# A streaming conv encoder on eight cores: fp32 weights split into two fp16 parts for nearly three quarters of the tiles

## The chip, the cores and the metric

The kernel runs on the 8 cores of one Trainium2 chip. The cores do not talk to each other: each computes its own share of the frames and reads all weights itself. The metric is the device time in microseconds of the slowest core. Before the change it was 245.15 us, the median of 3 runs (244.35 to 247.29).

## The reference

One layer of a chunk-causal encoder over 1024 prompt frames and 64 sample frames, D = 1024, in fp32. Cut to what matters:

```python
h = rms_norm(x, norm1_g)
a_val, a_gate, b_g, c_g, b_val, gates = split(h @ w_in)     # 512 each, gates 2 x 1024
u, new_a = causal_dwconv(a_val * sigmoid(a_gate), st_a, dw_a)      # 31 taps, 512 channels
y_a = silu(layer_norm(u + b_dw_a, ln_a_g, ln_a_b)) @ w_a_out
v, new_b = causal_dwconv(c_g * b_val, st_b, dw_b)                  # 3 taps
y_b = (b_g * v) @ w_b_out
g_a, g_b = split(sigmoid(gates + b_gate))
x = x + (g_a * y_a + g_b * y_b) @ w_o
h = rms_norm(x, norm2_g)
f_gate, f_val = split(h @ w_up)                                    # 2816 each
f_gate, new_f = causal_dwconv(f_gate, st_f, dw_f)                  # 3 taps
x = x + (silu(f_gate) * f_val) @ w_down
y = rms_norm(x, final_g)
```

The outputs are y for both groups and the last rows of the three convs.

## The kernel before

Each core has 136 output frames in two segments (72 and 64), plus the 32 frames of history that the convs need. Activations lie with channels on the 128 partitions and frames along the free dimension, so a tile of activations is 128 x 138 (140 or 168 with history). A **tile** of weights is 128 x 128 fp32. A **unit** is one output tile: 8 weight tiles (4 for `w_a_out` and `w_b_out`, 22 for `w_down`) summed in one of six PSUM banks. The units in the order of TensorE: AG, AV (gate and value of mixer A, 4 each), then for four j BC, BV, BG (mixer B), GB (its 8 merge gates), YB (8), GA (8), YA (8), WO (8), then for 22 f FG, FV (gate and value of the feed-forward), DN (8). That makes 944 weight tiles, 62 MB, and each core reads each of them once, in 59 chunks of 16 tiles (1 MB), on the queue of SyncE, into a ring of 8 chunks, `w_ring`. A slot is refilled when its units are done or, for split tiles, when their low parts are made.

A **whole** unit multiplies the fp32 tiles as they are (L529). A **split** unit (480 tiles: four GA, all WO, the FV from f = 4, eight of the FG, DN) works on a **piece** of 8 tiles, 128 x 1024. ScalarE rounds it times 256 to fp32r (`w_hi`, L751), and VectorE makes the rest in fp16 (`w_lo`, L1038, in two halves of 512 columns). TensorE multiplies `w_hi` with 276 columns, the activation's rounded part and its rest side by side (L546), and `w_lo` with an fp16 copy of it (L556). Main and second result lie side by side in the bank, and are added while the bank is emptied: ScalarE copies the second one out, and VectorE or GpSimd adds.

All order is written by hand, one instruction stream for each engine, with semaphores between them; an engine takes its instructions strictly in order. VectorE's order is the one that the prediction speaks of: after the root of x four times the GLU (L951 to L967), then 93 taps of the 31-tap conv (L980, L984; channel tiles 0 to 2), with the blocks of mixer B between them (L1002 to L1018). The fourth channel tile is done by ScalarE (product, L719) and GpSimd (sum, L452). Then YB, the LayerNorm chain (L1069 to L1091), YA, WO, the root of x2, and the loop over f: history into `f_gate` (L1179), three taps (L1193, L1197), the value (L1155), and beside them the halves of the pieces for f + 3. `SPLIT_BESIDE` (L161) says which pieces stand beside which f. In the loop GpSimd multiplies value and silu, keeps the state, makes the fp16 copy and the rest of the activation.

## Time and profile before

| | |
|---|---|
| median of 3 runs | 245.15 us |
| the profiled execution | 244.67 us, span of its slowest core 243.1 us (the eight cores: 240.3 to 243.1) |
| TensorE matmul / weight load | 223.6 / 216.9 us busy (92% / 89% of the span), 1924 each |
| VectorE | 190.4 us (78%), 557 instructions |
| ScalarE | 129.4 us (53%), 324 |
| GpSimd | 84.8 us (35%), 188 |
| DMA | 64.06 MB, 264 GB/s over the span |
| chain that ended last | TensorE 52%, VectorE 20%, issue 15%, ScalarE 4%, DMA 4% |
| mean granted clock, all cores | 0.958 to 0.971 |

"Busy" is the time in which an engine has an instruction under way. Neighbouring instructions of one engine overlap a little, so a row's duration is longer than the distance from one start to the next. An fp32 matmul has two records in the trace, every other one has one. A granted clock of 1.0 is 2.4 GHz, 0.5 is 1.2 GHz.

### The profile page before, as it was taken

Reading aid. Unit: us, or ns where it says so; the run is one execution under the profiler, and the core shown is the slowest. Engines: PE = TensorE matmul, PEld = TensorE weight load, DVE = VectorE, ACT = ScalarE, POOL = GpSimd, SP = SyncE. Lnnn points to the kernel's source line nnn. Section 1 sums busy time; section 2 is a strip of 40 time slices with the busy share of each in tenths; the row PEclk is TensorE's granted clock in tenths of the full one; section 3 lists DMA queues with packets and bytes.
Section 4 is the critical chain, followed back from the end, with each engine's and each line's share of the span. In section 5 each row is a group of like instructions: output and inputs, shape, how many; then the busy total and the mean of one; then the engine's idle time right before and its main releaser. Section 6 shows DMA issues by size and latency. Waiting matters only on the chain.

```text
span 243.1 us, 6825 instructions; the slowest of 8 cores (240.3 to 243.1 us)
## 1 busy us (share of the span) xinstructions
PE 223.6 (92%) x1924; PEld 216.9 (89%) x1924; DVE 190.4 (78%) x557; ACT 129.4 (53%) x324; POOL 84.8 (35%) x188
## 2 busy tenths in 40 slices
PE   6499999999995999999999999999999979999870
PEld 5299999999995999999999999999999968999860
DVE  1222689999999649888678999999999978984944
ACT  3100113568470149756647766567774669793830
POOL 2001601775300010000046776677666770121231
PEclk9659999999999799999999999999999997999997
DMA  5999999999999498899978999999999996991002
GB/s 102 226 327 325 342 332 330 341 321 336 325 340 329 181 274 266 311 276 283 307 278 280 295 313 325 341 325 332 305 328 309 298 326 258 242 15 3 4 0 93
DMA packets 12516, 64.06 MB, mean 264 GB/s; under 512 B 3648, under 2 KB 4416, under 8 KB 5056
## 3 DMA queue, kind: packets, MB, share of 16 engines
q1 hardware_dynamic: 12192, 63.49, 85.9%
q8 instruction: 16, 0.26, 0.6%
q14 instruction: 20, 0.16, 0.4%
q10 hardware_dynamic: 288, 0.15, 0.2%
HBM read 62.89 MB, written 0.74 MB: 262 GB/s over the span
## 4 chain that ended last, share of the span: by engine, by line
PE 52%; DVE 20%; issue 15%; ACT 4%; DMA 4%; another core or an unknown queue 2%; DVEq 1%; SPq 1%; ACTq 0%; POOL 0%; POOLq 0%
PE banks L529 24%; PE banks L546 18%; PE banks L556 8%; DVE sums L984 6%; DVE w_lo L1038 4%; DMA x<-x_t 4%; ACT w_hi L751 2%; DVE conv_b L991 2%; DVE sums L1197 1%; DVE sums L1193 1%; DVE gate_rs L954 1%; DVE conv_b L988 1%; ACT gate_sig L710 1%; DVE merged L1254 1%
## 5 line engine op out<-in xcount | busy, mean ns | idle before, releaser
L1038 DVE SCALAR_TENSOR_TENSOR w_lo<-w_ring,w_hi 128x512 f16<-128x512 f32 x120 | 84.8, 746 | 3.0 <-ACT w_hi L751 2.7
L751 ACT ACTIVATE w_hi<-w_ring 128x1024 fp32r<-128x1024 f32 x60 | 60.8, 1045 | 1.4 <-DMA w_ring<-weights 1.4
L546 PE MATMUL banks<-h_parts,w_hi 128*128 128x276 f32 (+1 forms) x304 | 49.0, 302 | 0.0
L529 PE MATMUL banks<-h_norm,w_ring 128*128 128x138 f32 (+1 forms) x384 | 45.7, 282 | 0.0
L529 PEld LDWEIGHTS banks<-h_norm,w_ring 128*128 128x128 f32 x384 | 45.5, 190 | 0.0
L546 PEld LDWEIGHTS banks<-h_parts,w_hi 128*128 128x128 f32 x304 | 41.0, 189 | 0.3
L434 POOL TENSOR_TENSOR root_col<-mean_col,minus_half 128x2 f32<-128x2 f32 x3 | 2.1, 704 | 75.5 <-DVE mean_col L912 75.5
L546 PE MATMUL banks<-act_parts,w_hi 128*128 128x276 f32 x176 | 26.6, 306 | 1.8 <-DVE act_parts L1222 0.9
L529 PE MATMUL banks<-h_raw,w_ring 128*128 128x168 f32 x128 | 23.2, 345 | 4.5 <-DVE h_raw L934 3.2
L546 PEld LDWEIGHTS banks<-act_parts,w_hi 128*128 128x128 f32 x176 | 24.5, 200 | 2.6 <-issue 2.3
L529 PEld LDWEIGHTS banks<-h_raw,w_ring 128*128 128x128 f32 x128 | 21.6, 217 | 5.7 <-issue 5.7
L556 PE MATMUL banks<-h,w_lo 128*128 128x138 f16 (+1 forms) x304 | 25.6, 224 | 0.0
L984 DVE SCALAR_TENSOR_TENSOR sums<-u,par,sums 128x148 f32<-128x148 f32 x87 | 24.8, 371 | 0.0
L529 PE MATMUL banks<-squares,w_ring 128*128 128x140 f32 x160 | 21.1, 285 | 0.0
L871 ACT ACTIVATE f_silu<-f_conv 128x138 f32<-128x138 f32 x22 | 7.0, 319 | 25.8 <-DVE f_conv L1197 25.8
L556 PEld LDWEIGHTS banks<-h,w_lo 128*128 128x128 f16 x304 | 18.3, 97 | 2.6
L475 POOL COPY f_state<-f_gate 128x2 f32<-128x2 f32 x44 | 13.5, 338 | 18.0 <-DVE f_gate L1179 18.0
L529 PEld LDWEIGHTS banks<-squares,w_ring 128*128 128x128 f32 x160 | 19.7, 190 | 0.0
L486 POOL TENSOR_TENSOR f_act<-gated_a,f_silu 128x138 f32<-128x138 f32 x21 | 19.0, 905 | 0.0
L452 POOL TENSOR_TENSOR conv_a<-conv_a,tap_product 128x148 f32<-128x148 f32 x30 | 15.0, 499 | 8.0 <-ACT tap_product L719 4.2
L757 ACT ACTIVATE f_value_rest<-banks 128x138 f32<-128x138 f32 x38 | 10.3, 271 | 10.7 <-PE banks L556 6.8
L529 PE MATMUL banks<-h,w_ring 128*128 128x140 f32 (+1 forms) x128 | 15.7, 282 | 0.0
(127 smaller groups left out, 293.2 us busy)
## 6 DMA issues: line engine op xcount, KB each, us to landing
w_ring<-weights SPq DMA_DIRECT2D x58, 1024.0 KB, 11.4
x<-x_t SPq DMA_DIRECT2D x4, 168.0 KB, 7.0
w_ring<-weights SPq DMA_DIRECT2D x2, 256.0 KB, 6.2
w_ring<-weights SPq DMA_DIRECT2D x1, 512.0 KB, 9.6
par<-params SPq DMA_DIRECT2D x1, 295.0 KB, 10.6
y_t<-merged SPq DMA_DIRECT2D x1, 276.0 KB
y_t<-merged SPq DMA_DIRECT2D x1, 138.0 KB
y_t<-merged ACTq DMA_DIRECT2D x1, 138.0 KB
```

The costliest lines, as they stand in the source:

```text
L452: pool.tensor_tensor(conv_a[:, c, :], conv_a[:, c, :], product, ALU.add).then_inc(tap_pool, 1)
L475: kept = pool.tensor_copy(f_state[:, f, seg * HF:(seg + 1) * HF], f_gate[:, f % 2, at:at + HF])
L486: pool.tensor_tensor(f_act[:, (f - 1) % 2, :], f_value[:, (f - 1) % 2, :], f_silu[:, (f - 1) % 2, :], ALU.mult).then_inc(act_done, 1)
L529: last = pe.matmul(bank(n, width), w_ring[:, chunk % RING, at * P:(at + 1) * P], rhs(k), start=k == 0, stop=k == UNIT_K[n] - 1)
L546: last = pe.matmul(bank(n, 2 * width), w_hi[:, q % PIECE_RING, at * P:(at + 1) * P], parts(k), start=k == 0, stop=apart and k == UNIT_K[n] ...
L556: last = pe.matmul(bank(n + 1, width) if apart else bank_rest(n, width), w_lo[:, q % PIECE_RING, at * P:(at + 1) * P], low(k), start=apart ...
L751: act.activation(w_hi[:, q % PIECE_RING, :], raw_piece(q), ACT.Copy, scale=SCALE).then_inc(w_hi_done, 1)
L757: act.activation(dst, bank_rest(n, W_OUT), ACT.Copy, scale=scale).then_inc(rest_out, 1)
L871: act.activation(f_silu[:, f % 2, :], f_conv[:, f % 2, :], ACT.Silu).then_inc(silu_done, 1)
L984: dve.scalar_tensor_tensor(out, src, w, so_far, ALU.mult, ALU.add).then_inc(tap_a, 1)
L991: dve.scalar_tensor_tensor(out, shifted(k), weight(k), out, ALU.mult, ALU.add).then_inc(tap, 1)
L1038: split = dve.scalar_tensor_tensor(w_lo[:, q % PIECE_RING, cols], raw_piece(q)[:, cols], SCALE, w_hi[:, q % PIECE_RING, cols].bitcast(F32) ...
```

## The change

A split tile now has all its parts in fp16. ScalarE rounds 256 w to fp16 (`w_hi`), and VectorE makes the rest 256 w - `w_hi` in fp16 (`w_lo`) in one instruction of 1024 columns. Activations are scaled (by 16 or 4) and also kept as two fp16 parts. TensorE adds three fp16 matmuls of 138 columns, hi x hi, hi x lo and lo x hi, into the same PSUM columns; nothing is left to add, and the scale is taken out by the instruction that empties the bank. 688 of the 944 tiles are split by the code (`WHOLE_GATES` is empty): all of mixer B's input units, all GA and WO, FG and FV from f = 4, DN. The ring of pieces holds 14 instead of 7, and the pieces stand 4 f ahead instead of 3.

The 31-tap conv is halved: two channel tiles on VectorE (62 taps), two by ScalarE and GpSimd. In the feed-forward ScalarE makes the first tap, VectorE the other two, and VectorE multiplies value and silu straight from PSUM; GpSimd only makes the low part of the activation, and copies the state once at the end. x comes in two transfers that carry `norm1_g`, and the first chunk in four quarters. The core of the diff:

```diff
-SPLIT_MERGE = 4
...
+SPLIT_B = 4
+SPLIT_MERGE = 8
 SPLIT_FROM = 4
...
-PIECE_RING = 7
+PIECE_RING = 14
...
+B_BEFORE_LAST_GATE = min(2, len(B_UNITS))
+B_AFTER_GATES = min(6, len(B_UNITS))
+B_BESIDE = [[q for q in (B_AFTER_GATES + 2 * j, B_AFTER_GATES + 2 * j + 1) if q < len(B_UNITS)] for j in range(KB)]
...
-TAPS_FIRST, TAPS_BETWEEN = 9, 18
-
-CONV_DVE = 3
-
-PRODUCTS = 4
+TAPS_FIRST, TAPS_BETWEEN, TAPS_BESIDE_YB = 4, 2, 9
+
+CONV_DVE = 2
+
+PRODUCTS = 6
...
+                sp.dma_start(g1_and_x[:, 0:X_CUT], x_first).then_inc(x_in[0], 16)
+                sp.dma_start(w_ring[:, 0, 0:quarter], w_quarters[0]).then_inc(w_first[0], 16)
+                sp.dma_start(g1_and_x[:, X_CUT:], x_second).then_inc(x_in[1], 16)
+                for i in range(1, QUARTERS):
+                    sp.dma_start(w_ring[:, 0, i * quarter:(i + 1) * quarter], w_quarters[i]).then_inc(w_first[i], 16)
...
-                        last = pe.matmul(bank(n, 2 * width), w_hi[:, q % PIECE_RING, at * P:(at + 1) * P], parts(k),
-                                         start=k == 0, stop=apart and k == UNIT_K[n] - 1)
...
+                        rounded = w_hi[:, q % PIECE_RING, at * P:(at + 1) * P]
+                        if need_hi:
+                            need_hi(k)
+                        pe.matmul(bank(n, width), rounded, hi(k), start=k == 0, stop=False)
+                        if need_lo:
+                            need_lo(k)
+                        pe.matmul(bank(n, width), rounded, lo(k), start=False, stop=False)
                     for k, q, at in tiles:
                         if k == 0 or at == 0:
                             pe.wait_ge(w_lo_done, q + 1)
...
+                        last = pe.matmul(bank(n, width), w_lo[:, q % PIECE_RING, at * P:(at + 1) * P], hi(k),
+                                         start=False, stop=k == UNIT_K[n] - 1)
...
+                        split_unit(n, width, lambda k: h_hi[:, k, c0 - C_CV:], lambda k: h_lo[:, k, c0 - C_CV:],
+                                   lambda k: pe.wait_ge(h_hi_done, KD), lambda k: pe.wait_ge(h_lo_done, KD))
...
                 for f in range(KF):
...
+                    act.wait_ge(f_gate_done, f + 1)
+                    act.activation(f_conv_acc[f % 2], f_gate[:, f, 0:W_OUT], ACT.Copy,
+                                   scale=col("dw_f", f)).then_inc(tap_first, 1)
...
+                def lower_weights(q):
+
+                    dve.wait_ge(w_hi_done, q + 1)
+                    dve.scalar_tensor_tensor(w_lo[:, q % PIECE_RING, :], raw_piece(q), W_SCALE,
+                                             w_hi[:, q % PIECE_RING, :], ALU.mult, ALU.subtract).then_inc(w_lo_done, 1)
...
+                gate_u(0)
+                gate_u(1)
+                for k in range(KD // 2):
+                    lower_h(k)
+                gate_u(2)
+                for k in range(KD // 2, KD):
+                    lower_h(k)
+                for q in range(B_BEFORE_LAST_GATE):
+                    lower_weights(q)
+                gate_u(3)
+                for q in range(B_BEFORE_LAST_GATE, B_AFTER_GATES):
+                    lower_weights(q)
```

How the change moves VectorE's instructions is seen best in its order. First the place of mixer B, of the kernel before: the block of one j (`cv` from the bank of BV, the 3-tap conv, `q_b` with the bank of BG), then 18 taps of the long conv (`sums<-u`).

```order
L1002 TENSOR_TENSOR cv<-banks,c_gate 128x76
L1004 TENSOR_TENSOR cv<-banks,c_gate 128x64
L1007 COPY cv<-cv 128x2
L1009 COPY_PREDICATED cv<-own,par 128x2
L1011 COPY_PREDICATED cv<-own,par 128x2
L988 TENSOR_SCALAR conv_b<-cv,par 128x148
L991 SCALAR_TENSOR_TENSOR conv_b<-cv,par,conv_b 128x148 x2
L1018 TENSOR_TENSOR q_b<-banks,conv_b 128x138
L984 SCALAR_TENSOR_TENSOR sums<-u,par,sums 128x148 x18
```

The same place of the changed kernel, from `cv`'s last copy on:

```order
L984 COPY_PREDICATED cv<-own,par 128x2
L991 TENSOR_SCALAR conv_b<-cv,par 128x148
L963 SCALAR_TENSOR_TENSOR sums<-u,par,sums 128x148 x2
L994 SCALAR_TENSOR_TENSOR conv_b<-cv,par,conv_b 128x148
L963 SCALAR_TENSOR_TENSOR sums<-u,par,sums 128x148 x2
L994 SCALAR_TENSOR_TENSOR conv_b<-cv,par,conv_b 128x148
L963 SCALAR_TENSOR_TENSOR sums<-u,par,sums 128x148 x2
L1000 SCALAR_TENSOR_TENSOR q_b<-banks,conv_b 128x138
L891 SCALAR_TENSOR_TENSOR w_lo<-w_ring,w_hi 128x1024 x2
```

Six taps moved into the block, the others behind the fourth block, and two low parts of 1024 columns, which TensorE's next B units wait for, stand at its end.

Second the loop over f, two f of the kernel before (one with a split gate unit, one without):

```order
L1038 SCALAR_TENSOR_TENSOR w_lo<-w_ring,w_hi 128x512
L1193 TENSOR_SCALAR sums<-f_gate,par 128x138
L1038 SCALAR_TENSOR_TENSOR w_lo<-w_ring,w_hi 128x512
L1197 SCALAR_TENSOR_TENSOR sums<-f_gate,par,sums 128x138
L1038 SCALAR_TENSOR_TENSOR w_lo<-w_ring,w_hi 128x512 x2
L1197 SCALAR_TENSOR_TENSOR f_conv<-f_gate,par,sums 128x138
L1174 TENSOR_TENSOR f_gate<-banks,f_gate_rest 128x140
L1155 SCALAR_TENSOR_TENSOR gated_a<-banks,f_value_rest 128x138
L1179 COPY_PREDICATED f_gate<-own,par 128x2x2
```

and one f of the changed kernel, all of which are alike from f = 5 on:

```order
L1120 COPY_PREDICATED f_gate<-own,par 128x2x2
L891 SCALAR_TENSOR_TENSOR w_lo<-w_ring,w_hi 128x1024
L1108 SCALAR_TENSOR_TENSOR f_act<-banks,f_silu 128x138
L1129 SCALAR_TENSOR_TENSOR sums<-f_gate,par,sums 128x138
L891 SCALAR_TENSOR_TENSOR w_lo<-w_ring,w_hi 128x1024
L1134 SCALAR_TENSOR_TENSOR f_conv<-f_gate,par,sums 128x138
```

The first tap and the addition are gone, the product with silu has come, and every f has two whole pieces where two f had three.

## Rows read from the trace of the kernel before

**Rows 1.** The page, span in 40 slices of 6.1 us: busy, granted clock, DMA in tenths

```profile
PE   6499999999995999999999999999999979999870
DVE  1222689999999649888678999999999978984944
PEclk9659999999999799999999999999999997999997
DMA  5999999999999498899978999999999996991002
```

**Rows 2.** Timeline of TensorE: start us, length us, line, operation, count, idle time before

```profile
32.78 37.98 PE L529 MATMUL banks<-h_norm,w_ring 128*128 128x140 f32 x320
70.59 5.82 PE L529 MATMUL banks<-q_b,w_ring 128*128 128x138 f32 x48
79.21 3.78 PE L529 MATMUL banks<-q_b,w_ring 128*128 128x138 f32 x16 [2.79 <-DVE merged L1055]
...
118.22 3.29 PE L529 MATMUL banks<-h,w_ring 128*128 128x140 f32 x26
```

**Rows 3.** Timeline of VectorE, the loop over f: its start, two iterations, its last value

```profile
126.66 0.30 DVE L1171 TENSOR_TENSOR f_gate<-banks,rs 128x140 f32<-128x140 f32 x1
...
153.35 0.16 DVE L1179 COPY_PREDICATED f_gate<-own,par 128x4 f32<-128x4 int32 x1
...
160.20 0.16 DVE L1179 COPY_PREDICATED f_gate<-own,par 128x4 f32<-128x4 int32 x1
...
198.93 0.29 DVE L1155 SCALAR_TENSOR_TENSOR gated_a<-banks,f_value_rest 128x138 f32<-128x138 f32 x1
```

**Rows 4.** Timeline of TensorE, fp16 matmuls: last three tiles of WO(0), WO(1); DN(2)

```profile
107.56 0.36 PE L556 MATMUL banks<-h,w_lo 128*128 128x138 f16 x3
...
108.28 0.44 PE L556 MATMUL banks<-h,w_lo 128*128 128x138 f16 x3
...
210.30 1.53 PE L556 MATMUL banks<-act,w_lo 128*128 128x138 f16 x22
```

**Rows 5.** Timeline of VectorE, lowering of activations and of weights; the last beside GpSimd

```profile
72.25 1.78 DVE L1029 SCALAR_TENSOR_TENSOR h_parts<-h_norm,h_parts 128x138 fp32r<-128x138 f32 x8
73.95 4.90 DVE L1038 SCALAR_TENSOR_TENSOR w_lo<-w_ring,w_hi 128x512 f16<-128x512 f32 x8
...
147.09 0.97 DVE L1038 SCALAR_TENSOR_TENSOR w_lo<-w_ring,w_hi 128x512 f16<-128x512 f32 x1
```

**Rows 6.** Timeline of VectorE from the root of x to the second B block

```profile
24.96 0.33 DVE L951 TENSOR_TENSOR gate_in<-banks,rs 128x168 f32<-128x168 f32 x1 [3.29 <-ACT rs L698]
...
34.16 1.10 DVE L980 TENSOR_SCALAR sums<-u,par 128x148 f32<-128x148 f32 x3
...
36.93 0.24 DVE L1002 TENSOR_TENSOR cv<-banks,c_gate 128x76 f32<-128x76 f32 x1
...
39.39 5.11 DVE L984 SCALAR_TENSOR_TENSOR sums<-u,par,sums 128x148 f32<-128x148 f32 x18
```

**Rows 7.** Timeline of VectorE, LayerNorm of mixer A, from the centring to the last product

```profile
83.38 0.91 DVE L1069 TENSOR_TENSOR centred<-conv_a,sums 128x138 f32<-128x138 f32 x4
...
86.81 0.30 DVE L904 TENSOR_TENSOR picked<-sums,ident 128x138 f32<-128x138 f32 x1 [0.97 <-PE sums L565]
...
90.98 1.29 DVE L1038 SCALAR_TENSOR_TENSOR w_lo<-w_ring,w_hi 128x512 f16<-128x512 f32 x2 [1.34 <-ACT w_hi L751]
...
94.76 0.93 DVE L1091 TENSOR_TENSOR q_a<-centred,squares 128x138 f32<-128x138 f32 x4
```

**Rows 8.** Timeline of VectorE, products of YA(2) and YA(7)

```profile
100.63 0.30 DVE L1111 TENSOR_TENSOR gated_a<-banks,gates_a 128x138 f32<-128x138 f32 x1
...
105.36 0.30 DVE L1111 TENSOR_TENSOR gated_a<-banks,gates_a 128x138 f32<-128x138 f32 x1 [0.17 <-DVE merged L1117]
```

**Rows 9.** Timeline of TensorE, down projection: DN(1)'s first part, DN(7)'s last

```profile
201.69 4.55 PE L546 MATMUL banks<-act_parts,w_hi 128*128 128x276 f32 x22
...
232.84 1.53 PE L556 MATMUL banks<-act,w_lo 128*128 128x138 f16 x22
```

More of the change, by code:

```diff
@@ L163 @@
-SPLIT_LAST = list(range(SPLIT_BESIDE[-1][-1] + 1, last_piece(1) + 1))
-SPLIT_AFTER = [range(last_piece(m + 1) + 1, last_piece(m + 2) + 1) if m + 2 < KD else [] for m in range(KD)]
+GA_FIRST, WO_FIRST = len(B_UNITS), len(B_UNITS) + len(GA_UNITS)
+F_FIRST = WO_FIRST + KD
+DN_FIRST = F_FIRST + len(F_UNITS)
+SPREAD_PIECES = lambda first, counts: [list(range(first + sum(counts[:i]), first + sum(counts[:i + 1])))
+                                       for i in range(len(counts))]
+B_BEFORE_LAST_GATE = min(2, len(B_UNITS))
@@ new lines @@
+LEAD = 4
+FFN_PIECES = [[PIECE_OF[FIRST_TILE[n]] for n in (FG(f), FV(f)) if n in F_UNITS] for f in range(KF)]
+SPLIT_BESIDE = [FFN_PIECES[f + LEAD] if f + LEAD < KF else [DN_FIRST + 2 * (f + LEAD - KF), DN_FIRST + 2 * (f + LEAD - KF) + 1]
+                for f in range(KF)]
+SPLIT_LAST = list(range(SPLIT_BESIDE[-1][-1] + 1, last_piece(3) + 1))
+SPLIT_AFTER = [range(last_piece(m + 3) + 1, last_piece(m + 4) + 1) if m + 4 < KD else [] for m in range(KD)]
+assert [q for some in SPLIT_BESIDE for q in some] + SPLIT_LAST + [q for some in SPLIT_AFTER for q in some] == list(
+    range(F_FIRST, PIECES))
@@ L173 @@
     N_PARAMS += _count
-X_PARTS = [(0, 2), (2, 4), (4, 6), (6, 8)]
-X_PART_OF = [i for i, (a, b) in enumerate(X_PARTS) for _ in range(a, b)]
-W_FIRST = CHUNK // 4
+X_HALF = KD // 2
+X_CUT = KD + X_HALF * W_ALL
+QUARTERS = 4
+W_FIRST = CHUNK // QUARTERS
 WARM_UP = 9
@@ L300, in build_program @@
         conv_acc = [sums[:, 1, c * 2 * CONV_SEG:(c + 1) * 2 * CONV_SEG] for c in range(CONV_DVE)]
-        f_conv_acc = [sums[:, 0, s * W_OUT:(s + 1) * W_OUT] for s in range(2)]
+        f_conv_acc = [sums[:, s, 0:W_OUT] for s in range(2)]
         sum_x2 = sums[:, 1, 0:W_F]
@@ new lines, in _ @@
+                for seg, at in enumerate((LA, W_F - HF)):
+                    pool.tensor_copy(f_state[:, :, seg * HF:(seg + 1) * HF],
+                                     f_gate[:, :, at:at + HF]).then_inc(f_state_done, 1)
+                for m in range(2, KD):
+                    pool.wait_ge(sq_done, SQ_X3 + m)
+                    if m > 2:
+                        pool.wait_ge(add_done, ADD_X2 + m - 2)
+                    pool.tensor_tensor(total[:, 0:W_OUT], squares[:, 0, 0:W_OUT] if m == 2 else total[:, 0:W_OUT],
+                                       squares[:, m - 1, 0:W_OUT], ALU.add).then_inc(add_done, 1)
@@ L532, in unit, with split_unit @@
                         last.then_inc(unit_done, 1)
-                def split_unit(n, width, parts, low, need=None, need_low=None, ks=None, apart=False):
+                def split_unit(n, width, hi, lo, need_hi=None, need_lo=None, ks=None):
                     ks = ks or range(UNIT_K[n])
@@ L553, in split_unit @@
                             pe.wait_ge(w_lo_done, q + 1)
-                        if need_low:
-                            need_low(k)
-                        last = pe.matmul(bank(n + 1, width) if apart else bank_rest(n, width),
-                                         w_lo[:, q % PIECE_RING, at * P:(at + 1) * P], low(k),
-                                         start=apart and k == 0, stop=k == UNIT_K[n] - 1)
+                        last = pe.matmul(bank(n, width), w_lo[:, q % PIECE_RING, at * P:(at + 1) * P], hi(k),
+                                         start=False, stop=k == UNIT_K[n] - 1)
                     if ks[-1] == UNIT_K[n] - 1:
-                        last.then_inc(last_low_done if apart else unit_done, 1)
+                        last.then_inc(unit_done, 1)
                 def mean(out, weight, width, adds, *more):
@@ L945, in _, with gate_u @@
                 dve.wait_ge(par_in, 16)
-                for j in range(KA):
+                def gate_u(j):
                     s = j % 2
@@ L1199, in _ @@
-                    tap(0)
-                    for q, half in beside[1:2]:
-                        split_weights(q, [half])
-                    tap(1)
-                    for q, half in beside[2:]:
-                        split_weights(q, [half])
-                    tap(2)
+                    acc = f_conv_acc[f % 2]
+                    dve.wait_ge(tap_first, f + 1)
+                    dve.scalar_tensor_tensor(acc, g[:, 1:1 + W_OUT], col("dw_f", KF + f), acc,
+                                             ALU.mult, ALU.add).then_inc(tap_f, 1)
```

660 lines of the change are left out of this document (276 added, 384 removed).

## The prediction

> **What bounds the kernel now.** I read the page's slices first [rows 1]. TensorE is at 9 tenths or more almost everywhere, and so are the DMA engines until slice 34. Only one of them can set the pace. From 32.78 us on, 160 fp32 tiles (two records each) take 37.8 us, up to the row that starts at 70.59 [rows 2]. That is 0.236 us a tile, 3.8 us for a megabyte of 16 tiles, so TensorE sets the pace there, and the ring of weights fills. Then the slice string of VectorE: 8s and 9s in the same places. Two stretches show it as the one that is waited for. At 79.21 TensorE resumes after 2.79 us, released by VectorE's `merged` [rows 2]. And between the iterations at 153.35 and 160.20 [rows 3] there is no idle time on VectorE: 6.85 us for two feed-forward units f. So two engines are near full, and what the change gives to TensorE must be weighed against what it puts on VectorE.
>
> **TensorE's part.** A split tile becomes three fp16 matmuls of 138 columns. Spacing: 22 fp16 matmuls take 1.53 us and 3 take 0.36 [rows 4], so (1.53-0.36)/19 = 62 ns each, 187 ns a tile, 1.5 us a unit of 8 tiles, 3.0 us for a gate and a value unit. Against 236 ns for an fp32 tile that is 49 ns saved on each of the 208 newly split tiles (688 now against 480), about 10 us if nothing else gets in the way. The Trainium skill (TensorE: Matmul & The Clock Gate, "Wait — 56ns, not 53.3ns?") has warm matmuls start every N/2.4 ns plus 2.5, which is 60 ns here; with that the last stage below would be 0.9 us shorter, and the forecast 247.1.
>
> In the B and GA units every hi-half matmul carries a wait on a semaphore that is already there. The nearest rows are the last three fp16 matmuls of WO(0) and WO(1), which carry such waits: 0.36 and 0.44 us for three [rows 4]. That bounds the price at 0 to 40 ns each; I take some 8 ns, 0.5 us in all, as it lies mostly under VectorE's chain.
>
> **VectorE's part: the price of a piece.** Lowering (the low part of a weight piece) was done in halves of 512 columns: 8 in 4.90 us, 0.61 each. Eight lowerings of 138 columns take 1.78 us, 0.21 each [rows 5]. So a column costs (0.61-0.21)/374 = 1.07 ns, and one piece of 1024 columns 0.61+0.54 = 1.15 us. Next to a busy GpSimd a half took 0.97 us as a record [rows 5], some 0.3 us longer; for a piece that is 0 to 0.6 us more. There are 86 pieces instead of 60: 26 more, 30 us. Removed: 31 of the 93 long conv taps at 0.285 (18 in 5.11 us [rows 6]), 8.8 us; the first tap of each of the 22 feed-forward convs, about 6 us; the additions of the second PSUM half, some 5 us. VectorE's load is about 10 us higher before the relief from GpSimd, so the order in which it works decides, stage by stage:
>
> 1. *B units.* Now all 12 need lowered weights, and the low parts stand in VectorE's order between the gates and the conv blocks. From 24.96 [rows 6]: four gates 9.2 (up to the row at 34.16), 8 lowerings of h 1.8, 12 pieces 13.8, extra beside GpSimd on the last six 0.9 (0 to 3.6), 4 taps 1.2, three blocks. A block ran from 36.93 to 39.39, 2.46 us; with six taps between its dependent ones (1.7, of which the gaps swallow about 0.5) it is 3.7, so 11.1. Sum 63.0, plus TensorE's last low pass 0.5: **63.5**. It was 32.8 + 96 x 0.236 = 55.5. The split that saves TensorE 4.7 us here costs 8.
> 2. *GB and YB*, 96 fp32 tiles, 22.7 us. TensorE idles three times for about 3.3 us in the B stage. After 2.8 us idle the 8 tiles at 79.21 took 3.78 us instead of 1.9 [rows 2], and slice 14 shows a granted clock of 0.7 [rows 1], so part of it ran at 1.2 GHz. I take 1.0 us (0 to 3.4). The GA units start at 87.2, not 82.8. VectorE follows from YB(0), ready at 80.5: 8 products, 9 taps, 3 additions, 4 pieces, 9.9 us, to 90.4. It had been idle before that, which gives nothing back.
> 3. *LayerNorm chain.* Centred to q_a took 83.38 to 95.7 [rows 7]: 12.3 us. Off: four additions 0.85, two halves 1.2, the waits of 0.97 and 1.34 that the rows show, and 0.4 after them. On: 4 pieces, 4.6. So 12.1 us, q_a at 102.5. TensorE's GA units (12 us) wait for the variance inside it and end with it, about 104.
> 4. *YA, WO.* Two pieces, then eight products at 0.95 (the rows 100.63 and 105.36 are five m apart [rows 8]) and three pieces: 104.8 + 7.6 + 3.45 = 115.9; the last `merged` part 0.8 later, 116.7. Of WO, 54 tiles are left, 10.1 us: **126.8**, where it was 118.2 [rows 2].
> 5. *Feed-forward loop.* From WO's end, 118.2, to the loop's first row, 126.66 [rows 3], it took 8.4 us. Two pieces (2.4 us) stood in front of the loop and now come inside it; they lay partly beside the root's own way through TensorE and ScalarE, so 6.0 to 8.4; I take the middle, 7.3. Start 134.1. The pair of 6.85 us holds 6 halves (3.66); off two first taps and one addition 0.75, on 4 pieces 4.6: 7.04 us, 3.5 us per f as an upper bound, with GpSimd as busy as before. Without its interference (own ops: two pieces 2.3, two taps 0.54, product 0.21, copy 0.07) it is 3.12, the lower bound. GpSimd keeps one of its four jobs per f, so I take 3.17, above TensorE's 3.0: VectorE sets the pace. 22 x 3.17, plus 1.8 for h2's low parts and 1.7 for the two-step first four, is 73.2 us. It took 72.5 before (126.66 to 199.2 [rows 3]). End **207.3** against 199.2: nothing is won in the longest stage.
> 6. *Down projection.* From the last product to TensorE 0.85 us (1.8 before; the product is made at once and the last low part is not behind a second multiplication). Then 0.6 + 7 x 66 x 0.0624 = 29.4, and 1.6 for a slow start: TensorE waits about 4 us ahead of it, and 22 records took 4.55 us where full speed gives about 3.0 [rows 9]. That is 239.2. Before, the last unit ended at 232.84 + 1.53 = 234.4. Here 3.3 us come back.
> 7. *Tail* 8.7 us before (234.4 to 243.1), less one VectorE step, 8.2. *Start*: x in two transfers with 0.24 MB less ahead of its second half, g1 with it: 1.0 us earlier (0 to 2), though the second quarter of weights now lands behind x.
>
> Sum: 239.2 + 8.2 - 1.0 = 246.4 us of span. The profiled execution took 244.67 with a span of 243.1; the same 1.6 on top gives **248.0 us**, 1.2% over the median of 245.15, which the profiled run lies 0.5 below. The moved work that I cost at nothing: half the long conv on ScalarE and GpSimd (62 products and additions, done by about 82, needed at 86), covered by GB and YB; gone if ScalarE's order is late. The DMA engines: a megabyte per 3.17 us is 331 GB/s, about what they do with the ring open [rows 1], but the ring gives eight chunks of lead at the loop's start, so it hides.
>
> **Rivals.**
> *A, pieces cost less; TensorE stays the bound (faster).* The second operand and the GpSimd traffic shrink, and a piece costs 0.9 us with no interference. Then B is 3.9 shorter, the LayerNorm chain 1.0, YA 1.2, and the loop runs at TensorE's 3.0 (18 x 0.17 = 3.1): 9.2 off, 238.8 us. For it: no row shows a lowering with one fp16 operand. Against: 1.07 ns a column in both sizes [rows 5]. The Trainium skill (VectorE: DVE Perf Modes, "What auto-detection actually checks") asks for every tensor to be 16 bits wide before such an instruction doubles its rate, and the raw weights stay fp32, so by it A fails; no row here shows the mixed case. Point of decision: 1.0 us a piece. Chance 0.25, wider errors of my sums on that side included.
> *B, the clock stays down (slower).* The three gaps in B, the wait for the variance and for `merged`'s last parts each bring TensorE to 1.2 GHz as at 79.21. Up to 1.7 us each instead of the 1.0 in my sum for all: 3.4 at GB, 1.7 at GA, 1.7 at WO, 253.8 us. For it: both gaps of that size in the trace were followed by slow rows [rows 2, 9]. Against: at half speed a B unit takes 3.0 us, two still fit in a block, and TensorE is then busy. Chance 0.2. The same size would come from ScalarE, which now carries two roundings and the first tap per f: at 3.4 us per f the loop ends 5 us later; chance 0.1.
>
> **Numbers.** My forecast has 0.45: 248.0, own range 243.5 to 252.5 from the bounds above. The range 238 to 254.5 reaches from A to B. 2% is about what a measurement of this kernel can tell. Faster by over 2% (under 240.2): A and a little of the rest, 0.28. Slower by over 2% (over 250.1): B, ScalarE and the upper end of mine, 0.32. Within: 0.40.
>
> **What would show it.** `w_lo` records near 1.3 us, spaced 1.15; TensorE waiting for `w_lo` between 44 and 64 us and its first GB tile near 62 to 64; VectorE idle for some 7 us before YB; 3.17 us between two copies into `f_gate` with no idle time on VectorE; fp16 matmuls 62 ns apart. A first GB tile before 57 us, or 3.0 us per f with TensorE unbroken, would make me wrong toward A; long ScalarE queues before `tap_first` or a granted clock of 0.5 beyond 70 us toward the slower side.

## The result and the profile after

The changed kernel takes **266.79 us**, the median of 4 runs (263.75 to 270.18); the kernel before took 244.75 beside it (243.3 to 247.29). The ratio is 1.088, 95% interval 1.074 to 1.102: slower. I had forecast 248.0, with a range of 238 to 254.5.

In some runs a pair of cores shows a mean granted clock of 0.85 to 0.88 where the others show 0.95 to 0.98, and then sets a higher time, so the ratios compare the faster runs of each kernel alone. Beside the times I give the median span of the cores whose clock is 0.945 or above, below called the cores at full clock: 240.2 us for the kernel before, 257.2 for the changed one. A long stop of TensorE can take a core under that mark too, so this median leaves out some of the cores that the stops hit hardest.

The profiled execution took 266.12 us. First the view of all cores, where the kernel before had spans of 240.3 to 243.1:

```profile
core: us from the first to the last instruction, mean granted TensorE clock
core 0: 262.5 us, clock 0.957
core 1: 253.2 us, clock 0.968
...
core 5: 264.4 us, clock 0.943
```

Eleven microseconds lie between cores that run the same program on the same amount of data. A price that is the same for every core cannot explain that; something hits some cores harder. The page of the slowest core, slices of 6.6 us [rows 1]:

```profile
PE   7699999879999799979999789999999769319980
DVE  1426799999709947595639999999999969704004
PEclk9799999997999979997999999999999979957997
DMA  6999999998698996179965999999999997000002
L891 DVE SCALAR_TENSOR_TENSOR w_lo<-w_ring,w_hi 128x1024 f16<-128x1024 f32 x86 | 105.7, 1245 | 3.7 <-ACT w_hi L686 3.7
L477 POOL TENSOR_TENSOR act_lo<-f_act,act_hi 128x138 f16<-128x138 f32 x21 | 22.7, 1079 | 44.4 <-ACT act_hi L823 44.4
L540 PE MATMUL banks<-act_hi,w_lo 128*128 128x138 f16 x176 | 13.7, 236 | 8.9 <-issue 8.9
```

In slices 35 and 36 TensorE falls to 3 and 1 tenths, in the down projection, where all weights have landed; in slice 36 VectorE is idle too. The last row names the stop: 8.9 us, "issue", which is time in which an engine waited for nothing in the program. The timeline of TensorE there (start us, length us, ..., idle time before):

```profile
226.63 0.22 PE L536 MATMUL banks<-act_lo,w_hi 128*128 128x138 f16 x1 [0.98 <-issue]
...
227.65 0.28 PE L540 MATMUL banks<-act_hi,w_lo 128*128 128x138 f16 x2
236.81 2.46 PE L540 MATMUL banks<-act_hi,w_lo 128*128 128x138 f16 x20 [8.88 <-issue]
...
246.73 1.52 PE L540 MATMUL banks<-act_hi,w_lo 128*128 128x138 f16 x22
250.73 1.52 PE L540 MATMUL banks<-act_hi,w_lo 128*128 128x138 f16 x22
```

A unit takes 4.00 us at full clock (246.73 to 250.73), just as forecast. The stop is what is new, and after it the rows run at 1.2 GHz for a while: 20 matmuls in 2.46 us. On core 0 the longest stop is 5.66 us, on core 1 only 1.54. The kernel before has stops of 0 to 1.1 us. (By a stop I mean idle time of TensorE that no wait in the program explains.)

The profile lists a DMA queue of instructions, q8, with packets of 16 KB: 23 of them for the 2,612 matmuls and their weight loads here, 16 for the 1,924 of the kernel before. I take it to be TensorE's; no view names its reader. The DMA view of three stretches, 218 to 226, 226 to 238 and 238 to 250 us (queue: packets, MB, share of 16 engines' time):

```profile
DMA packets 2267, 0.31 MB, mean 39 GB/s; under 512 B 2250, under 2 KB 2250, under 8 KB 2250
q1 hardware_dynamic: 2266, 0.30, 68.6%
...
q8 instruction: 1, 0.02, 3.1%
...
q8 instruction: 2, 0.03, 1.1%
```

In the middle stretch one 16 KB packet of instructions took 3.1% of 16 x 12 us, 6.0 us; in the third stretch two took 1.1% together, about 1.0 us each. Ahead of the slow one stand 2,266 packets, nearly all under 512 bytes, worth 0.3 MB and 69% of the engines' time: the stores of the states. From 212 to 226.5 us no packet of q8 starts at all, where the next ones start 7 us apart (238.43, 245.62, 252.91):

```profile
q1 hardware_dynamic: 2558, 2.32, 78.5%
q14 instruction: 1, 0.01, 0.3%
```

So the packet comes late, at 226.59, and is slow. It does not cover the stop by itself: it landed near 232.6, and TensorE resumed at 236.81. What fills those 4.2 us no view shows. The kernel before has the stores too, and on two of its cores the same slow packet: its slowest core, 210 to 225 us:

```profile
q8 instruction: 1, 0.02, 2.5%
```

That is 2.5% of 16 x 15 us, 6.0 us, and yet TensorE stops there for 0.2 us only. It needs its instructions more slowly: 44 matmuls in the 4.23 us of a unit (44 rows of `act_parts` and `act`), where the changed kernel runs 66 in 4.00, and its packets of q8 start 10 and 13 us apart there (207.55, 217.85, 230.77).

The second finding stands in the B units. Consecutive fp16 matmuls of core 5:

```profile
32.01 0.22 PE L533 MATMUL banks<-h_hi,w_hi 128*128 128x140 f16 x1
32.14 0.22 PE L536 MATMUL banks<-h_lo,w_hi 128*128 128x140 f16 x1
32.26 0.22 PE L533 MATMUL banks<-h_hi,w_hi 128*128 128x140 f16 x1
```

They start 126 ns apart, where [rows 4] and the down projection have 61. Every one of them carries a wait for `h_hi` or `h_lo` that is satisfied.

Stage by stage against my sum, on the slowest core:

| stretch | forecast | measured | difference |
|---|---|---|---|
| start to the first B tile | 31.8 | 29.1 | -2.7 |
| B units | 30.7 | 32.9 | +2.2 |
| GB, YB | 23.7 | 23.5 | -0.2 |
| GA until the first YA tile | 16.8 | 22.5 | **+5.7** |
| YA, WO | 22.8 | 23.0 | +0.2 |
| to the loop over f | 7.3 | 7.4 | +0.1 |
| loop over f to its last product | 73.2 | 74.7 | +1.5 |
| down projection | 31.9 | 43.0 | **+11.1** |
| tail | 8.2 | 8.3 | +0.1 |

The anchors are these rows of TensorE and VectorE (first GB tile, first YB, first mean before GA, first YA, first feed-forward unit, the loop's first row, the last sum):

```profile
62.02 1.22 PE L515 MATMUL banks<-h_norm,w_ring 128*128 128x138 f32 x4
77.94 7.72 PE L515 MATMUL banks<-q_b,w_ring 128*128 128x138 f32 x64
85.50 0.40 PE L548 MATMUL sums<-total,mean_of_a 128*128 128x138 f32 x2
108.01 1.16 PE L515 MATMUL banks<-q_a,w_ring 128*128 128x138 f32 x8
130.98 1.28 PE L515 MATMUL banks<-h,w_ring 128*128 128x140 f32 x9
138.38 0.30 DVE L1118 TENSOR_TENSOR f_gate<-banks,rs 128x140 f32<-128x140 f32 x1 [1.29 <-ACT rs L678]
256.09 0.45 PE L548 MATMUL sums<-total,mean_of_d 128*128 128x138 f32 x2
```

### The profile page after: what moved, and what is told of

It is laid out like the page before. It is cut to its first block, busy times and chain, and to the rows that moved or that the text cites. A ratio compares the mean times of both kernels' runs of the same rounds, so it can differ in the third digit from the quotient of the medians.

```text
span 264.4 us, 8188 instructions; the slowest of 8 cores (253.2 to 264.4 us)
## 1 busy us (share of the span) xinstructions
PE 229.9 (87%) x2612; PEld 214.6 (81%) x2612; DVE 188.4 (71%) x452; ACT 157.3 (59%) x341; POOL 79.0 (30%) x126
## 4 chain that ended last, share of the span: by engine, by line
PE 51%; DVE 18%; issue 18%; ACT 7%; DMA 2%; DVEq 1%; ACTq 0%; SPq 0%
PE banks L515 16%; PE banks L533 12%; PE banks L536 12%; PE banks L540 11%; DVE w_lo L891 6%; ACT w_hi L686 3%; DMA g_and_x<-x_second 2%; DVE f_conv L1134 2%; ACT sums L811 1%; DVE sums L963 1%; ACT f_gate L805 1%; DVE h_lo L1139 1%; DVE gate_rs L915 1%; ACT gate_sig L700 1%; DVE merged L1167 1%
## 5 line engine op out<-in xcount | busy, mean ns | idle before, releaser
L891 DVE SCALAR_TENSOR_TENSOR w_lo<-w_ring,w_hi 128x1024 f16<-128x1024 f32 x86 | 105.7, 1245 | 3.7 <-ACT w_hi L686 3.7
L686 ACT ACTIVATE w_hi<-w_ring 128x1024 f16<-128x1024 f32 x86 | 87.7, 1043 | 1.2 <-remote 1.1
L533 PE MATMUL banks<-h_hi,w_hi 128*128 128x138 f16 (+1 forms) x512 | 82.6, 226 | 4.4 <-ACT w_hi L686 2.2
L536 PE MATMUL banks<-h_lo,w_hi 128*128 128x138 f16 (+1 forms) x512 | 83.3, 226 | 2.1 <-DVE h_lo L1052 1.6
L533 PEld LDWEIGHTS banks<-h_hi,w_hi 128*128 128x128 f16 x512 | 50.2, 98 | 12.3 <-issue 7.4
L536 PEld LDWEIGHTS banks<-h_lo,w_hi 128*128 128x128 f16 x512 | 50.3, 98 | 6.7 <-issue 2.5
L540 PE MATMUL banks<-h_hi,w_lo 128*128 128x138 f16 (+1 forms) x512 | 43.9, 229 | 2.1 <-DVE w_lo L891 2.1
L540 PEld LDWEIGHTS banks<-h_hi,w_lo 128*128 128x128 f16 x512 | 34.7, 100 | 3.1 <-issue 2.3
L477 POOL TENSOR_TENSOR act_lo<-f_act,act_hi 128x138 f16<-128x138 f32 x21 | 22.7, 1079 | 44.4 <-ACT act_hi L823 44.4
L533 PE MATMUL banks<-act_hi,w_hi 128*128 128x138 f16 x176 | 24.7, 235 | 2.3 <-ACT act_hi L823 1.2
L536 PE MATMUL banks<-act_lo,w_hi 128*128 128x138 f16 x176 | 24.7, 234 | 2.3 <-POOL act_lo L477 1.0
```

The source lines that it names most:

```text
L477: pool.tensor_tensor(act_lo[:, f, :], f_act[:, f % 2, :], act_hi[:, f, :], ALU.subtract).then_inc(act_lo_done, 1)
L533: pe.matmul(bank(n, width), rounded, hi(k), start=k == 0, stop=False)
L536: pe.matmul(bank(n, width), rounded, lo(k), start=False, stop=False)
L540: last = pe.matmul(bank(n, width), w_lo[:, q % PIECE_RING, at * P:(at + 1) * P], hi(k), start=False, stop=k == UNIT_K[n] - 1)
L686: act.activation(w_hi[:, q % PIECE_RING, :], raw_piece(q), ACT.Copy, scale=W_SCALE).then_inc(w_hi_done, 1)
L891: dve.scalar_tensor_tensor(w_lo[:, q % PIECE_RING, :], raw_piece(q), W_SCALE, w_hi[:, q % PIECE_RING, :], ALU.mult, ALU.subtract).then_inc ...
```

## Experiments

**First question: the stop and the satisfied waits.**

*One wait per unit.*

```diff
-    lambda k: pe.wait_ge(h_hi_done, KD), lambda k: pe.wait_ge(h_lo_done, KD))
+    lambda k: k or pe.wait_ge(h_hi_done, KD), lambda k: k or pe.wait_ge(h_lo_done, KD))
```

> Only edit to the changed kernel: in the B and GA units TensorE waits once for the high and once for the low parts of h, at the first tile, where it waited before each of 16 matmuls. Theory W (each wait that is already satisfied costs TensorE some 64 ns, since the fp16 matmuls of these units stand 126 ns apart and those of the down projection 61): they come to 60 to 62 ns, a B unit from 2.5 to 1.5 us where VectorE's low parts are there in time, the stretch from the first GA unit to the first YA unit from 22.3 to 16 to 18 us; VectorE's low parts then bind the B stage, which gains 0 to 2 us. In all 5 to 8 us less than the changed kernel, 259 to 262 us. Rival R (the spacing comes from something else of these units, their weights or VectorE's traffic): spacing stays near 126 ns and the time near 266.8. The stop of TensorE in the down projection stays in both.

Measured 260.07 us (255.5 to 264.4, 5 runs); cores at full clock 245.4, though these are only 18 of 40 spans, since cores with a stop drop out (in the profiled run cores 3 and 4 still have stops of 5.1 and 4.5 us). On core 2, which had no long stop:

```profile
84.31 0.22 PE L533 MATMUL banks<-h_hi,w_hi 128*128 128x138 f16 x1
84.37 0.22 PE L536 MATMUL banks<-h_lo,w_hi 128*128 128x138 f16 x1
...
44.91 0.65 PE L540 MATMUL banks<-h_hi,w_lo 128*128 128x140 f16 x8 [4.29 <-DVE w_lo L891]
51.61 0.65 PE L540 MATMUL banks<-h_hi,w_lo 128*128 128x138 f16 x8 [1.98 <-DVE w_lo L891]
58.02 0.65 PE L540 MATMUL banks<-h_hi,w_lo 128*128 128x140 f16 x8 [1.70 <-DVE w_lo L891]
59.98 2.21 PE L515 MATMUL banks<-h_norm,w_ring 128*128 128x138 f32 x17
```

The spacing is 60 ns. In B the gain is 2 us, since TensorE now waits 8.0 us for VectorE's low parts, as step 1 said; from the mean to the first YA tile (82.62 to 100.50) it takes 17.9 us instead of 22.5. That core's span is 245.0 us; my sum was 246.4.

*State stores moved.* Four store instructions move ahead of weight chunk 24 in SyncE's queue.

```diff
+                    if c == 24:
+                        sp.wait_ge(u_done, KA)
+                        sp.wait_ge(cv_done, KB)
+                        for seg, (ua, ca) in enumerate(((U_SEG - HA, CV_SEG - HB), (LB, LB))):
+                            sp.dma_start(state_a[seg], u[:, :, seg, ua:ua + HA]).then_inc(stored, 16)
+                            sp.dma_start(state_b[seg], cv[:, :, seg, ca:ca + HB]).then_inc(stored, 16)
```

> Only edit to the changed kernel: SyncE issues the four stores of state_a and state_b before weight chunk 24 (near 90 us) instead of after the last chunk (209 us); state_f stays. Theory S (the stop of 5.7 to 8.9 us of TensorE in the down projection, released by nothing in the program, is its instructions arriving late: the 16 KB packet of the instruction queue at 226.6 us took 6.0 us where others take about 1, right behind thousands of packets of 8 to 352 bytes): the stops shrink to under 2 us on every core, the spans of the cores come within 4 us of one another, and the time is 255 to 259 us. Rival P (TensorE runs through its program faster there than instructions can be fetched, whatever the stores do): stops and time as they were, 264 to 269 us. If the stores disturb as much where they are now, a stop or a longer wait appears near 90 to 100 us.

Measured 268.91 us, ratio 1.090 (1.081 to 1.098): nothing gained. But the stop went where the stores went. Core 0: SyncE's first store, TensorE in the GA units, and the DMA queues from 86 to 110 and, last row, from 110 to 112 us:

```profile
87.30 0.64 SPq L410 DMA_DIRECT2D state_a<-u  x1
...
104.44 0.22 PE L537 MATMUL banks<-h_lo,w_hi 128*128 128x138 f16 x1
113.99 0.29 PE L534 MATMUL banks<-h_hi,w_hi 128*128 128x138 f16 x1 [9.33 <-issue]
...
q1 hardware_dynamic: 2482, 2.90, 114.1%
q14 instruction: 1, 0.01, 0.4%
...
q8 instruction: 1, 0.02, 4.7%
```

All eight cores have a stop of 8.3 to 9.9 us there, none a long one in the down projection any more, and a weight chunk issued at 104.68 us, behind the stores, took 16.8 us to land. For 24 us no packet of q8 starts. The one that then does is not slow, 4.7% of 16 x 2 us, 1.5 us; on all eight cores it starts at 109.4 to 111.7 us, 23 to 28 us after the one before it, and TensorE resumes 1.3 to 1.5 us after it has landed. So a late packet goes with the stop on every core; it need not be slow as well, as the one of the changed kernel was. The prediction of theory S for the time missed, since I took the place to be harmless; its clause that a stop would then appear earlier came true (it named 90 to 100 us, the stop began at 103 to 105), and that is stronger evidence than a gain would have been. P, which ties the stop to the down projection, falls.

*Both edits.*

> Both edits together: one wait per B and GA unit for h, and the stores of state_a and state_b before chunk 24. W and S add up: 247 to 252 us, that is what the first two runs take off, summed, within 2 us. If TensorE, ahead by 6 us, only waits longer for VectorE at the loop over f, the first edit gives less here than alone. P: only what the first edit gives, 259 to 262.

Measured 263.21 us, ratio 1.075 (1.069 to 1.081). Six of the eight profiled cores have a stop of 7.7 us or more, and seven a span of 254 us or more; core 0, whose largest stop was 2.6 us, has 246.9. The expectation of 247 to 252 missed, and only that core comes near it.

*No state stores* (state_a, state_b and state_f are left out).

> The changed kernel without its stores of state_a, state_b and state_f (those three outputs are left out; all else is done). S: no stop of TensorE over 1 us in the down projection on any core, the packets of its instruction queue there take 0.9 to 1.5 us, time 253 to 257 us, at or a little under the kernel that only moves two of them. P: time and stops as in the changed kernel, 264 to 269 us.

Measured 255.49 us (ratio 1.047, 1.042 to 1.052), spans 249.5 to 254.0, no stop over 1.3 us on any core and none over 0.9 in the down projection. So about half of the 22 us that were lost (22.0 over the kernel before, 11.5 without the stores) is the stores'. What was expected, 253 to 257 us, came true.

**Second question: is it storing, or how the bytes are cut?** GpSimd copies the kept columns into one tile ahead of the loop over f, and one transfer stores it:

```diff
-                for seg, (ua, ca) in enumerate(((U_SEG - HA, CV_SEG - HB), (LB, LB))):
-                    sp.dma_start(state_a[seg], u[:, :, seg, ua:ua + HA]).then_inc(stored, 16)
-                    sp.dma_start(state_b[seg], cv[:, :, seg, ca:ca + HB]).then_inc(stored, 16)
+                sp.wait_ge(ab_done, 4)
+                sp.dma_start(state_ab, ab_state[:, :, :]).then_inc(stored, 16)
```

> Only edit to the changed kernel: GpSimd copies the kept columns of u and cv into one tile (four copies, before the loop over f, where it idles), and SyncE stores them at the same place of its queue as one transfer of 1,024-byte packets, the same bytes in 128 packets instead of over 2,000 of 8 and 120 bytes; state_f (352-byte packets) stays. Theory S1 (it is the number of small packets that holds up the instruction packets): no stop of TensorE over 2 us on any core, 254.5 to 257 us, as the run without any state store. S2 (it is writing at all while the program runs): a stop remains in the down projection, 262 to 268 us.

Measured 258.32 us (255.46 to 260.3), ratio 1.054 (1.046 to 1.061); cores at full clock 252.2, against 251.9 without any store and 257.2 for the changed kernel. The DMA view of core 5 from 205 to 240 us:

```profile
q8 instruction: 5, 0.08, 0.9%
```

Five instruction packets in 0.9% of 16 x 35 us, 1.0 us each: same bytes, same place in the queue, no slow packet, and no stop over 1.4 us on any core. S1 holds. The Trainium skill (DMA: Bandwidth & Descriptors, "Why small descriptors are slow (HBM only)") names an overhead for each packet and descriptor. The traces agree that the same bytes in fewer packets cost less, and show further that another queue pays for it; by what path the stores hold up q8, no run shows.

*Gathered, with single waits.*

> The gathered store and the single wait for h together, on the changed kernel. S1 and W: the 255.5 us of the run without the stores less 6 to 8 us of TensorE time in the B and GA units, 246 to 249.5 us, and cores within 4 us of one another; my prediction's own sum was 248.0. If VectorE binds from the loop over f on whatever TensorE gains before it: 251 to 254.

Measured 255.09 us, ratio 1.046 (1.038 to 1.055); cores at full clock 245.8, and the undisturbed core of the profiled run 244.5. With the stops gone the single wait is worth 6.4 us on these cores (252.2 to 245.8). I can't say that the two repairs add up: the single wait alone had already brought them to 245.4, as that median leaves out the cores with stops. In all four runs some pair of cores ran at a lower clock: of 32 spans, 12 at a clock under 0.9. So the time missed my 246 to 249.5, and the cores at full clock put that on the clock. Core 4, the stretch 82 to 100 us (busy per engine, granted clock, DMA):

```profile
82.00:100.00 18.00, 16.20 (x171) 15.92 (x170) 16.01 (x41) 8.57 (x17) 0.90 (x2) 0.81 0.80 249
```

The granted clock of 0.81 is neither 1.2 nor 2.4 GHz. The Trainium skill (TensorE: Matmul & The Clock Gate, "Seeing it yourself") tells of a limiter that takes a die to 13/16 when three of its cores run dense matmuls; 0.81 agrees with the size, though here pairs of cores fell and not always whole dies.

*B units whole* (`SPLIT_B = 0` on top of the last).

> The same as the run before it, and the 12 B units left whole in fp32 (96 tiles less are split, 12 of 86 pieces less are lowered). My prediction's step 1 has the split of B save TensorE 4.7 us and cost 8 through VectorE's low parts: then the first GB tile comes 6 to 9 us earlier (near 52 us), and the kernel takes 239 to 243 us, unless the long conv on GpSimd, some 0.6 us an addition for 62 of them, is late for the sum of LayerNorm; then 3 to 5 us of it are lost again, 243 to 247. Rival (the split of B pays, as TensorE is the bound there): 249 to 252 us.

Cores at full clock: 237.4 us (234.5 to 238.6), 8.4 less than with B split, and 2.8 below the kernel before. The first GB tile has no row of its own, since B and GB now run on without a break; core 3:

```profile
29.17 37.98 PE L522 MATMUL banks<-h_norm,w_ring 128*128 128x140 f32 x320
66.99 1.23 PE L522 MATMUL banks<-q_b,w_ring 128*128 128x138 f32 x9
```

YB starts at 66.99 instead of 75 to 78. So the core of step 1 of the prediction is shown: it had the split of B cost 8 us on balance. (It was shown with single waits; the 4.7 us that the split saves TensorE were not measured by themselves.) The time is 251.37 (245.5 to 253.5, 6 runs), though: each of the six runs had at least one pair of cores near 0.87, 16 spans of 48. A gain on the free cores does not reach the metric.

*The kernel before, with gathered stores.*

> The kernel before with the gathered store alone. Its TensorE stops 0 to 1.1 us a core behind its state stores, its instruction packet there takes 2.3 us: S1 gives 0 to 1.5 us, ratio 0.994 to 1.0. If the stores hold up more than the stops show, up to 3 us.

243.52 us, ratio 1.001 (0.999 to 1.004). The same stores cost the kernel before nothing measurable, as its own largest stops were 1 us. The defect was there before; the change made it expensive.

**Third question: what does a satisfied wait cost?** The next four runs met a chip on which every core ran below a clock of 0.9, the kernel before among them (262.44 us), so their times compare only with each other.

*One wait per pair, added in DN(1) to DN(7).*

```diff
-                    split_unit(DN(m), W_OUT, lambda f: act_hi[:, f, :], lambda f: act_lo[:, f, :])
+                    split_unit(DN(m), W_OUT, lambda f: act_hi[:, f, :], lambda f: act_lo[:, f, :],
+                               lambda f: pe.wait_ge(act_hi_done, KF))
```

> The changed kernel with the gathered store, and one wait more: in DN(1) to DN(7) TensorE waits for act_hi, which is there long since, before each of the 154 hi-half matmuls. It measures the price of a satisfied wait by itself. W (64 ns each, as the spacings of 126 and 61 ns in the changed kernel have it): the distance from one of those units to the next goes from 4.0 to 5.4 us, the down projection gets 9.9 us longer, the kernel takes 265 to 268 us. My prediction's price, 8 ns: 1.2 us, 257 to 259 us; its upper bound, 40 ns: 6.2 us, 261.5 to 264.

259.57 us beside 262.44. All my numbers were for a full clock, but the last two units of core 2 ran at full clock:

```profile
238.09 1.52 PE L547 MATMUL banks<-act_hi,w_lo 128*128 128x138 f16 x22
242.09 1.52 PE L547 MATMUL banks<-act_hi,w_lo 128*128 128x138 f16 x22
```

4.00 us a unit, as without the 154 waits. So all three forecasts missed, the 64 ns per wait too: a wait before every second matmul is free.

*Two waits per pair, on two semaphores, and on one.*

> The changed kernel with the gathered store; in DN(1) to DN(7) TensorE waits before every hi-half matmul, in turn for act_hi and act_lo, both there long since (308 waits instead of 154, two semaphores instead of one). Theory E (a wait before every matmul is more than TensorE's instruction stream hides, one per pair it hides): 44 of the 66 matmuls of a unit come to stand 126 ns apart instead of 61, a unit takes 6.9 us instead of 4.0. Theory A (it is the change between two semaphores): the same here. Theory B (something of the B and GA units alone): 4.0 us. The rest of the kernel as in the one with the gathered store.

> As the run before it, but both waits are for act_hi: a wait before every matmul, on one semaphore. Theory E: 6.9 us a unit as there. Theory A: 4.0 us. Theory B: 4.0 us in both.

279.11 and 274.82 us (one run each), beside 243.32. Core 3 of the second, the low-half rows of two consecutive units:

```profile
228.39 1.52 PE L547 MATMUL banks<-act_hi,w_lo 128*128 128x138 f16 x22
235.23 1.52 PE L547 MATMUL banks<-act_hi,w_lo 128*128 128x138 f16 x22
```

6.84 us a unit in both runs, as theory E has it (6.9). Theory B has 4.0 in both, theory A in the second. A wait before every matmul doubles the spacing of matmuls of 138 columns; which semaphore it is does not matter.

**Fourth question: what else could be had?**

*B whole, waits left in* (the gathered store and `SPLIT_B = 0`).

> The changed kernel with the gathered store and the 12 B units whole in fp32; the waits in the GA units stay as they were. Against the kernel with the gathered store alone (255.5 to 258.3 us): the first GB tile near 52 us instead of 62, of which the GA units and VectorE's pieces beside them give nothing back, 246 to 249 us. Rival (only the single wait made room for it, and the B units now end late for another reason, the long conv on GpSimd): 251 to 255.

256.14 us beside 262.44, ratio about 0.976, on the chip with the low clock. There it has the shorter time, but the run before it, with B split and waits that cost nothing, has 259.57, so whole B units are worth 3.4 us at that clock. My figures, for full clock, are not tested by it.

*GA pieces early.* GpSimd's and TensorE's orders stay; ScalarE rounds the GA pieces beside GB(1) to GB(7), VectorE lowers four of them ahead of YB.

```diff
-GA_ROUNDED_BESIDE_GB = [[], [], [], [], [], [], [GA_FIRST], [GA_FIRST + 1]]
+GA_ROUNDED_BESIDE_GB = [[], [GA_FIRST], [GA_FIRST + 1], [GA_FIRST + 2], [GA_FIRST + 3], [GA_FIRST + 4], [GA_FIRST + 5], [GA_FIRST + 6]]
+                for q in range(GA_BEFORE_YB):
+                    lower_weights(GA_FIRST + q)
```

> The kernel with single waits, gathered store and whole B units (cores at full clock 235 to 238.5 us of span), with the eight GA pieces rounded beside GB(1) to GB(7) and lowered before and beside YB, where VectorE idled 6.5 us, instead of inside the LayerNorm chain. If that chain sets the pace there (TensorE waited 3.5 us for the variance's sum), the first YA tile comes 4 to 5 us earlier and the cores at full clock take 230 to 234 us of span. Rival: YB's products then come late by the pieces in front of them, and the gain is under 1 us. Pairs of cores at a granted clock near 0.86 are expected here too, and set the time: 240 to 248 us.

> The same kernel as with the early GA pieces, for its time beside the kernel before at full clock. Moving the pieces out of the LayerNorm chain was to bring the first YA tile 4 to 5 us earlier than in the kernel with whole B units (92.4 us at full clock, so 87.5 to 88.5), and cores at full clock to 230 to 234 us of span; with no core disturbed 232 to 236 us against 243 to 244. Rival: pairs of cores fall to a granted clock near 0.86 in most of its runs, as in the kernel with whole B units, and it takes 244 to 250 us, no faster than the kernel before.

With all cores at low clock 251.70 us beside 262.44 (ratio about 0.96); on the later run 250.82 beside 243.32, ratio 1.013 (1.011 to 1.016, from three of its seven runs), cores at full clock 243.2. There the move cost 6 us (243.2 against 237.4 with whole B units) instead of winning 4. ScalarE and TensorE of core 2 tell why:

```profile
62.62 1.06 ACT L694 ACTIVATE w_hi<-w_ring 128x1024 f16<-128x1024 f32 x1 [6.42 <-DMA w_ring<-weights]
...
69.17 1.18 PE L523 MATMUL banks<-q_b,w_ring 128*128 128x138 f32 x8 [1.46 <-ACT gates_b L753]
```

The first rounding stood in ScalarE's queue 6.42 us before its chunk had landed, and the gates of YB behind it; on that core the first YA tile comes at 97.3 us, against 91.5 with whole B units alone. Neither the forecast nor its rival had the ring in it.

*The kernel before, x in two halves* (`X_PARTS = [(0, 4), (4, 8)]`).

> The kernel before, with x loaded in two halves instead of four quarters, as the changed kernel does it. In the changed kernel the B units start 3.7 us earlier, where I had forecast 1.0. If the loading order is the cause: first h_norm tile of B near 29 to 30 us instead of 32.8, and 2 to 3.5 us off the kernel, ratio 0.985 to 0.992. If it is the smaller packets of g1 and of the quarters of weights, laid out anew in the changed kernel: under 1 us.

> The same kernel as the one before with x in two halves, beside the kernel before at full clock. In the last run, all cores at a lower clock, its B units began near 33 us as in the kernel before, so the order of loading alone gave little: I now expect 0 to 1 us off and a ratio of 0.995 to 1.003. A ratio under 0.99 would bring the order of loading back.

261.73 beside 262.44, and 242.47 beside 243.32: ratio 0.996 (0.994 to 0.998). So the order of loading gives 0.9 us. It is the one version whose time comes out ahead of both kernels on a chip at full clock, by less than 2%. Most of the 3.7 us that the changed kernel's B units start earlier comes from something else of its start; the new layout of g1 and of the quarters was not tried alone.

## Why the prediction was wrong

The forecast case was a loss of 3 us; the loss was 22.

1. *Down projection (step 6), 31.9 us forecast, 43.0 measured.* This is the step that failed most. I costed TensorE's instructions at nothing. 9.9 us are the two stops, the rest the slow clock after them. The missing term is in no rival either. That the state stores cause the stops is shown: they moved with the stores and went away with them, and also when 2,048 packets of 8 and 120 bytes became 128 of 1 KB. That they do so by holding up the 16 KB packet of instructions is read from the traces, most clearly from the moved stores, where TensorE resumes 1.3 to 1.5 us after it lands; in the changed kernel 4.2 us between landing and resuming stay open. The trace of before held the slow packet, 6.0 us, and I had not asked for it. There it cost 0.2 us; a stage that runs half as many matmuls again in the same time meets its next instructions before they are there. That the rate of matmuls is what turns a late packet into a stop is read from these two traces; no run changed the rate alone.
2. *The satisfied waits, 0.5 us forecast.* I bounded one at 0 to 40 ns by two rows of three matmuls that also held real waits [rows 4], and took 8. In B and GA, with one before each hi-half matmul of both kinds, it is 64 ns on each of 16 matmuls a unit. Removing them gives 6.4 us (252.2 to 245.8, cores at full clock): my term was 6 us short. I had also counted only half of them. The law is not a price per wait either, as the two runs in the down projection show.
3. *B units (step 1), right in kind and nearly in size.* VectorE's pieces bound them (8.0 us of waits once TensorE is free of its own), 30.7 forecast, 32.9 measured.
4. *VectorE's price of a piece, right.* 1.15 us forecast. Two units of the loop:

```profile
178.07 0.16 DVE L1120 COPY_PREDICATED f_gate<-own,par 128x4 f32<-128x4 int32 x1
178.14 1.22 DVE L891 SCALAR_TENSOR_TENSOR w_lo<-w_ring,w_hi 128x1024 f16<-128x1024 f32 x1
179.28 0.29 DVE L1108 SCALAR_TENSOR_TENSOR f_act<-banks,f_silu 128x138 f32<-128x138 f32 x1
...
181.16 0.16 DVE L1120 COPY_PREDICATED f_gate<-own,par 128x4 f32<-128x4 int32 x1
```

   From 178.14 to 179.28 a piece takes 1.14 us, with no idle time between rows; the period is 3.09 us (3.17 forecast). The loop as a whole took 1.5 us longer than forecast, so its first four units and its end cost 3 us more than my 3.5. By the Trainium skill (VectorE: DVE Perf Modes, "What auto-detection actually checks") the doubled rate wants every tensor 16 bits wide, and the raw weights are fp32; the 1.1 ns a column agree. Rival A falls with it.
5. *GB, YB, YA, WO, the root, the tail:* within 0.2 us each.
6. *Start (step 7), 1.0 us forecast, 3.7 measured*, in my favour. Most of its cause is open. A price that I had not in the sum is GpSimd's `act_lo`: 1,079 ns a row, far above the 0.21 us of such an operation on VectorE [rows 5]. It is hidden except for 1.04 us at the last units.
7. *Rival B (the clock stays down)* had the right sign and the wrong place. A lower clock in B and GA was not what made the changed kernel slow. But of its 32 spans 4 ran under 0.9, and 12 of 32 and 16 of 48 in the two repaired versions, against 4 of 288 for the kernel before in the runs beside them. That a denser stream of fp16 matmuls draws the low clock is the likeliest reading; it was not tested by itself, and the chip on which all cores ran low shows that it depends on more than the kernel.

With both repairs the cores at full clock take 245.8 us, where my sum for the slowest core had 246.4. Part of that is luck: the start came 2.7 us earlier than forecast, and covers for misses the other way, such as the 1.5 us that the loop over f took longer.

## What to carry to other kernels

Count for TensorE what feeds it, too: the instruction packets stand among the packets of the same DMA engines, so look up where thousands of small packets are issued and gather them into a few rows of a kilobyte; here, moving them only moved the stop. Put a wait once where its condition first holds, not before every matmul of a loop. And read a split of one more stage by the engine that prepares the parts: leaving the B units whole was worth 8.4 us on the cores at full clock.

## What the hardware showed that I had not expected

- One 16 KB instruction packet came late and took 6.0 us behind 2,266 small ones, against 1.0 us; TensorE stood still for 8.88 us on one core and 1.54 on another, in the same program. With the stores moved, no instruction packet started for 24 us, and TensorE stood still for 8.3 to 9.9 us on all eight cores.
- A satisfied wait before every second fp16 matmul of 138 columns costs nothing (4.00 us for 66), one before each makes the hi and lo halves 126 ns apart instead of 61 (6.84 us for 66).
- Pairs of cores go to a granted clock of 0.81 in long stretches. The median span of the cores under 0.9 lies 6 us above that of the cores at full clock with both repairs (251.6 and 245.8), 11 us with B whole (248.4 and 237.4), and 21 us in the kernel before (261.3 and 240.1); a kernel can gain 8 us on its free cores and lose it all in the slowest pair.
